# All of the second layer's adaLN modulation vector computed during the first layer's MLP

### What does this kernel compute?

```python
def adaln(cond, w_mod, b_mod):
    m = jax.nn.silu(cond) @ w_mod + b_mod
    return jnp.split(m, N_MOD, axis=-1)

def trunk_layer(x, cond, attend, ...):
    shift1, scale1, gate1, shift2, scale2, gate2 = adaln(cond, w_mod, b_mod)
    h = rms_norm(x, norm1_g) * (1.0 + scale1) + shift1
    u = h @ w_in
    ...
    y = jnp.concatenate([y_pool, y_hy, y_na], axis=-1) @ w_out
    x = x + gate1 * y
    h = rms_norm(x, norm2_g) * (1.0 + scale2) + shift2
    x = x + gate2 * (jnp.square(jax.nn.relu(h @ w_up)) @ w_down)
    return x, k, v
```

### Which lines change?

The slabs 8 to 23 of the second layer leave its attention stages, whose lists of steps become empty for l == 1. The first layer's tail now has a slab after every 8 of the first 192 products of the MLP (fg 0, 1 and 2), where it had one after every 16 of the first 128. POOL issues the loads in the new order, between its squares and its weight loads, still with two buffers. The additions of b_mod for all three parts stand after fg 2 on DVE, which there waits for slab 23, and the attention of layer 1 neither adds them nor makes PE wait for them. Layer 0 is computed with its own slabs where they were.

```diff
--- before.py
+++ after.py
@@ -899,6 +899,8 @@
             sl0, steps = 8, (6, 10, 14, 18, 22, 26, 30, 34, 54, 60)
         else:
             sl0, steps = 18, (8, 16, 24, 32, 54, 60)
+        if l == 1:
+            sl0, steps = 24, ()
         A.reset(markB)
         sq = [A.s(f"sq{i}", [128, 512], BF16) for i in range(2)]
         rs = [A.s(f"rs{i}", [128, 512], F32) for i in range(2)]
@@ -1135,7 +1137,7 @@
                     pe_slab(slabs, l, sl0 + steps.index(s))
                 if 36 <= s < 52 and s % 4 == 0:
                     tr(0, (s - 36) // 4)
-            if hh == 1:
+            if hh == 1 and l == 0:
                 pe.wait_ge(*at("modv", l, 2))
             for g in range(4):
                 tr(1, g)
@@ -1705,8 +1707,8 @@
                         m = pe.matmul(BANK[n % 4], lhsT=ring[r % 4][:, k, (fc % 4) * 128:(fc % 4 + 1) * 128],
                                       rhs=hT[:, k, blk(b)], start=(k == 0), stop=(k == 7))
                     m.then_inc(*sig("up", l, fg, n))
-                    if not last and fg < 2 and n % 16 == 15:
-                        pe_slab(slabs, l + 1, fg * 4 + n // 16)
+                    if not last and fg < 3 and n % 8 == 7:
+                        pe_slab(slabs, l + 1, fg * 8 + n // 8)
                     if fg == 0 and n == 3:
                         N2.pe_sum(3, by)
                 for n, (dc, b) in enumerate(group(fg, "down")):
@@ -1722,8 +1724,8 @@
                     m.then_inc(*sig("down", l, fg, n))
                     if fg == 3 and not last and dc == 3 and b >= 1:
                         N1.pe_sum(b - 1, by)
-                    if not last and fg < 2 and n % 16 == 15:
-                        pe_slab(slabs, l + 1, fg * 4 + 2 + n // 16)
+                    if not last and fg < 3 and n % 8 == 7:
+                        pe_slab(slabs, l + 1, fg * 8 + 4 + n // 8)
             if not last:
                 N1.pe_sum(3, by)
 
@@ -1783,7 +1785,9 @@
                     if fg == 3 and not last and b >= 2:
                         N1.dve_scale(b - 2, dc)
                 if fg == 2 and not last:
-                    dve_modulation(l + 1, 0)
+                    dve.wait_ge(*at("slab", l + 1, 23))
+                    for part in range(3):
+                        dve_modulation(l + 1, part)
             if not last:
                 for b in (2, 3):
                     for k in range(8):
@@ -1816,8 +1820,8 @@
                         pool.wait_ge(*at("down", l, fg - 1, place(fg - 1, "down", 7, b)))
                     pool.tensor_tensor(out=actT[:, fc, blk(b)], in0=rl[n % 2][:, :], in1=rl[n % 2][:, :],
                                        op=ALU.mult).then_inc(*sig("sqr", l, fg, n))
-                    if not last and fg < 2 and n == 17:
-                        load_slab(slabs, l + 1, fg * 4 + 2, 0)
+                    if not last and fg < 3 and n % 8 == 1 and n > 1:
+                        load_slab(slabs, l + 1, fg * 8 + n // 8 + 1, 0)
                     if n == 17 and 1 <= fg < 3:
                         load(fg * 4 + 4)
                 if fg == 0:
@@ -1826,14 +1830,13 @@
                         prefetch("pool", l + 1)
                 if fg < 3:
                     load(fg * 4 + 5)
-                    if not last and fg < 2:
-                        load_slab(slabs, l + 1, fg * 4 + 3, 0)
+                    for x in range(5, 7 if not last else 5):
+                        load_slab(slabs, l + 1, fg * 8 + x, 0)
                     load(fg * 4 + 6)
-                    if not last and fg == 0:
-                        load_slab(slabs, l + 1, 4, 0)
+                    for x in range(7, 10 if not last else 7):
+                        if fg * 8 + x < 24:
+                            load_slab(slabs, l + 1, fg * 8 + x, 0)
                     load(fg * 4 + 7)
-                    if not last and fg == 0:
-                        load_slab(slabs, l + 1, 5, 0)
 
         def sp_tail():
             if not last:
```

### What does the profiler show before the change?

The page is one execution under the profiler, slowest core; times in us unless marked ns, Lnnn a source line. Parts: engine busy times, 40 slices in busy tenths (PEclk is TensorE's granted clock), DMA queues, the critical chain, the costliest instruction groups (busy, mean ns, idle before and its releaser), DMA issues.

```text
span 2476.3 us, 37979 instructions; the slowest of 8 cores (2450.3 to 2476.3 us)
## 1 busy us (share of the span) xinstructions
PE 2085.7 (84%) x12464; PEld 1046.4 (42%) x12464; DVE 1040.6 (42%) x1670; ACT 938.9 (38%) x1528; POOL 773.5 (31%) x762
## 2 busy tenths in 40 slices
PE   4587978696857888999999786787777789999999
PEld 1132354454434533444444363544345334444444
DVE  4534653444556943203031523534587451221303
ACT  3244367667611036232313546676501162112120
POOL 1023537051024613251514044240065304233240
PEclk7598989798879999999999888988899899999999
DMA  9678454927174560745240048554374502222213
GB/s 197 139 221 245 129 115 118 135 83 124 26 185 134 166 94 7 142 84 139 51 99 1 1 100 137 100 118 78 81 234 143 104 1 35 35 39 40 43 17 136
DMA packets 207891, 252.39 MB, mean 102 GB/s; under 512 B 11158, under 2 KB 160951, under 8 KB 206263
## 3 DMA queue, kind: packets, MB, share of 16 engines
q0 software_dynamic: 105056, 75.32, 22.4%
q1 hardware_dynamic: 98040, 143.20, 18.5%
q10 hardware_dynamic: 4608, 31.46, 3.9%
HBM read 267.58 MB, written 57.67 MB: 131 GB/s over the span
## 4 chain that ended last, share of the span: by engine, by line
PE 62%; DMA 11%; DVE 8%; issue 7%; ACT 7%; POOL 2%; POOLq 1%; SPq 1%; ACTq 0%; DVEq 0%
PE ps L1720 17%; PE ps L1705 17%; DMA slab<-w_mod 6%; PE ps L925 4%; PE ps L1692 4%; PE ps L1329 4%; PE ps L480 3%; PE ps L940 2%; PE ps L1446 1%; DMA oddt<-oddt 1%; PE ps L805 1%; POOLq L225 1%; ACT hT L350 1%; DMA ebx<-biasbank 1%; PE ps L1084 1%
## 5 line engine op out<-in xcount | busy, mean ns | idle before, releaser
L1780 DVE SCALAR_TENSOR_TENSOR xT<-ps,modv,xT 128x512 f32<-128x512 f32 x256 | 192.2, 751 | 662.4 <-PE ps L1720 662.4
L1705 PE MATMUL ps<-hT,wr 128*128 128x512 bf16 x2048 | 449.1, 382 | 17.4 <-ACT rl L1748 17.4
L1720 PE MATMUL ps<-yT,wr 128*128 128x512 bf16 x2048 | 444.1, 379 | 0.0
L1817 POOL TENSOR_TENSOR yT<-rl 128x512 bf16<-128x512 bf16 x256 | 265.2, 1038 | 321.9 <-ACT rl L1748 321.7
L1748 ACT ACTIVATE rl<-ps 128x512 bf16<-128x512 f32 x256 | 152.4, 597 | 489.7 <-PE ps L1705 478.8
L1705 PEld LDWEIGHTS ps<-hT,wr 128*128 128x128 bf16 x2048 | 200.9, 98 | 262.8 <-issue 25.7
L1720 PEld LDWEIGHTS ps<-yT,wr 128*128 128x128 bf16 x2048 | 200.1, 98 | 240.7
L1165 ACT ACTIVATE PT<-ps 128x576 bf16<-128x576 f32 (+7 forms) x256 | 156.3, 637 | 44.2 <-PE ps L1084 41.3
L1185 DVE TENSOR_TENSOR PT<-PT,ebt 128x576 bf16<-128x576 bf16 (+7 forms) x256 | 112.7, 449 | 142.6 <-ACT PT L1165 140.0
L925 PE MATMUL ps<-hT,wnext 128*128 128x512 bf16 x512 | 126.8, 392 | 7.0 <-POOLq L225 2.7
L1692 PE MATMUL ps<-yT,wo 128*128 128x512 bf16 x512 | 117.1, 391 | 17.3 <-POOLq L225 17.3
(11 more groups left out here) (181 smaller groups left out, 3063.9 us busy)
## 6 DMA issues: line engine op xcount, KB each, us to landing
slab<-w_mod POOLq DMA_DIRECT2D x40, 512.0 KB, 12.5
fr<-fwdE SPq DMA_DIRECT2D x64, 256.0 KB, 4.4
kb<-khat SPq DMA_DIRECT2D x64, 256.0 KB, 3.7
fr<-invE SPq DMA_DIRECT2D x64, 256.0 KB, 3.8
wr<-w_up POOLq DMA_DIRECT2D x16, 1024.0 KB, 10.5
wr<-w_down POOLq DMA_DIRECT2D x16, 1024.0 KB, 8.7
ebx<-biasbank ACTq DMA_DIRECT2D x16, 960.0 KB, 9.4
etab<-ebx ACTq DMA_DIRECT2D x16, 960.0 KB, 7.0
```

The source lines that it names most:

```text
L1705: m = pe.matmul(BANK[n % 4], lhsT=ring[r % 4][:, k, (fc % 4) * 128:(fc % 4 + 1) * 128], rhs=hT[:, k, blk(b)], start=(k == 0), stop=(k == 7))
L1720: m = pe.matmul(BANK[n % 4], lhsT=ring[r % 4][:, fc, (dc % 4) * 128:(dc % 4 + 1) * 128], rhs=actT[:, fc, blk(b)], start=(fc == 0), stop=(f ...
L1780: dve.scalar_tensor_tensor(out=xT[:, dc, blk(b)], in0=BANK[n % 4], scalar=modv[:, l, 40 + dc:41 + dc], in1=xT[:, dc, blk(b)], op0=ALU.mult ...
L1817: pool.tensor_tensor(out=actT[:, fc, blk(b)], in0=rl[n % 2][:, :], in1=rl[n % 2][:, :], op=ALU.mult).then_inc(*sig("sqr", l, fg, n))
```

### How long did it take before?

| | before |
| --- | --- |
| measured time (median of 3) | 2486.18 us |
| profiled execution, its own time | 2477.89 us |
| its span, slowest core | 2476.3 us |
| spans of the eight cores | 2450.3 to 2476.3 us |
| mean granted TensorE clock by core | 0.916 to 0.923 |
| PE busy | 2085.7 us (84%) |
| DVE busy | 1040.6 us (42%) |
| ACT busy | 938.9 us (38%) |
| POOL busy | 773.5 us (31%) |

### What did the forecast say?

The prediction took slab-load waits to bound the second layer's attention and TensorE the first layer's MLP. A gain of 34 us less a cost of 6 gave 28 us net, so 2458 us, range 2447 to 2472.

### What happened to the run time?

Change in run time: -0.71%.

The changed kernel took 2468.72 us in the median, against 2485.47 us of the kernel before in the same comparison: a ratio of 0.9929, with a 95% interval of 0.9907 to 0.995. That is faster by 17 us, inside the range of the prediction, but the predicted gain was 28 us.

A forecast was written before the change was run, and what follows sets the result against it.

The forecast's parts named there:

- Attention is limited by slab loads, not by TensorE: Second layer's attention: TensorE stands until slab loads land, with waits of 18.06, 14.19, 15.55 and 6.51 us among smaller ones.
- The two attention stages shrink to 60 us each, a gain of 38, counted as 34: Second layer's attention: scores fall from about 81 and 77 us to some 60 each, saving 38, counted as 34.
- 49 us for 54 steps: Second layer's attention: a stretch without slabs ran 0.9 us a step, so 54 steps need about 49 us.
- The allowance for cores with shorter waits: Attention gain counted as 34 us, not 38, for first steps on a slow clock and cores with shorter waits.
- A slab in the MLP costs 0.38 us, 16 of them 6 us: First layer's MLP: each added slab lengthens TensorE's gapless stream by 0.38 us, sixteen by 6 us.
- A slab has 27 us between the release of its buffer and its use, which the loads should meet: First layer's MLP: loads should land within the 27 us, and GpSimd has slack for 16 more issues.
- The way to the other side: First layer's MLP: late weight load or square stops TensorE, 3 us at 16 slabs, 48 us, about 2506; slower: chance 0.04.
- The predicted 34 - 6: Whole kernel: 34 us gained in the second layer's attention less 6 us of slabs in the first layer's MLP, net 28.

### Why the prediction had the direction right and the gain too large

The cause of the measured outcome: the second layer's attention lost its slab work (a slab is a load of 512 KB of w_mod and the 16 matmuls on it), which was worth 26.4 us in the mean of the cores (23.1 of them the waits for loads), and 15.3 us of that were given back in the first layer's MLP, where 16 more slabs cost 6 us of TensorE's time and one of them, slab 5, was waited for by up to 9.5 us. The kernel went from 2485.5 to 2468.7 us. With that one slab load issued ahead of the burst of weight loads it stood behind, and everything else as in the changed kernel, the MLP stage, which had taken 497 to 505 us by core, took 493, and the kernel took 2457.1 us, where the kernel before had 2480.9 in the same comparison.

1. *Attention is limited by slab loads, not by TensorE.* Right. With all slab matmuls kept in the old kernel's attention and only their loads taken away, the two stages took 66.6 and 66.8 us in the mean, against 80.1 and 76.4.

2. *The two attention stages shrink to 60 us each, a gain of 38, counted as 34.* The stages came to 65 us, on every core within 1 us. The rate was right: in the changed kernel the exponentials of one head, 16 steps, began 14.2 us after those of the head before (1543.65, 1557.89 and 1572.12 us on core 7), 0.89 us a step. All 64 steps at that rate are 57 us, so that 60 left 3 for the rest. (The prediction had 49 us for 54 steps, and no time for the other ten.) The ends took 8: the first head needed 15.0 us, at a granted clock of 0.70 in its first 10 us, and between the start of the last exponential (about 1585 us) and the next projection (1592) nothing hides the last products, the division and the transposes. The lengths of before were read from round ends too: 82.6 and 77.0 us, start to start, where the prediction had 81 and 77. On core 7 the gain was 18.0 + 12.1 = 30.1 us, and on the mean core 26.4. The allowance for cores with shorter waits was in the right direction and too small: on core 0 TensorE's waits for slabs were 16.0 us in the kernel before, against 23.7 on core 7. This term came out 7.6 us smaller than the 34 counted.

3. *A slab in the MLP costs 0.38 us, 16 of them 6 us.* Right as the price of the matmuls. With no wait on a load the stage was 492.9 us, and 487.0 + 16 x 0.38 is 493.1.

4. *A slab has 27 us between the release of its buffer and its use, which the loads should meet.* This is the step that failed. It was argued from the time that is there, with no landing time beside it. Slab 5 was the exception: its buffer comes free at the end of the first up group, where POOL first issues a weight load (1 MB), the prefetch of w_in (512 KB) and another weight load (1 MB), all within 3 us. On core 7 the slab was issued 4 us after its buffer came free, 24 us before its use was due. It landed after 26.1 to 33.3 us, by core, and the waits were 2.4 to 9.5 us. The sum for core 7 closes: 16 x 0.38 = 6.1 us for the slabs, 9.5 us of waiting, 2.0 us for the slower matmuls after it (15.80 instead of 13.84 us), together 17.6, and the stage grew from 487.0 to 504.6 us. The trace of before had the warning: behind the same burst a slab took 24.6 to 32.1 us to land, by core, in a schedule in which it had about twice the time.

5. *Why that load was so slow*, on which the prediction had no step. It has two parts: what stands ahead of it in its own queue, and what ScalarE's queue moves meanwhile (the loads and stores of the bias tables). Issued ahead of the burst, slab 5 landed in 6.0 to 9.9 us and was not waited for. With only the prefetch taken out of the burst it landed after 28.0 us on core 7 instead of 33.3, and the wait was 3.3 us there and 0 to 4.6 on all cores. With the bias tables moved away, and the burst untouched, it landed within 22.2 us on any core, and was not waited for. So either part taken away as a whole ends the wait, and neither alone explains the 33 us. The Trainium skill, in "DMA: Bandwidth & Descriptors", section "Issuing engines are not separate DMA queues", says that transfers started by different engines run on the same 16 DMA engines and interleave. The run with the tables moved away agrees: the weight loads of the burst landed in 14.7 us instead of 20.8 on core 7. A kernel with both parts taken away was not tried, and why slab 5 landed in 26.1 us on core 0 and in 33.3 on cores 5 and 7 stays open.

6. *The way to the other side, as the prediction named it: a late load stops TensorE in the MLP, where nothing hides it, 3 us at each of 16 slabs.* The mechanism was named rightly, and it took 9 us of the gain in the mean of the cores, a little more than the overrated gain in attention did. It came at one slab instead of 16, and so cost at most 11.5 us with its slower clock, on core 7, instead of 48.

Net: 26.4 - 15.3 = 11 us from the three stages themselves, and about 3 more from the projections, the Hyena stage and pooling beside them, which nothing here explains. The predicted 34 - 6 was missed by 8 us in the first term and by 9 in the second. That the medians moved by 17 us and not by these 14 is not accounted for: the time up to the first layer's MLP, which the change leaves alone, differs by some us from core to core and from one execution to the next (919 to 940 us on the cores of before), and the slowest core is one that came late to it. By the 14 us alone the time would have been about 2471 us, at the upper end of the range (2472): that it fell inside with room to spare is in part luck.

### What carries over to other kernels?

Moving work from a stage that waits on loads into one that is limited by TensorE pays the difference between the waits and the bare price of the work (here 26 against 6 us), but only if every load keeps its time in the new place. Check each load for what is issued just before it in the same queue, at its worst landing time in the trace and not at the median: one load of 24 behind a burst cost 11.5 us on the core that waited longest, about twice the price of all 16 added slabs. Where a burst can't be avoided, put the load with the nearest use first; here one load moved gave back 9 us of the stage in the mean of the cores, and 12 on those that had waited longest.

### What did the runs show of the hardware that was not expected?

- The end of a load's issue says nothing of its landing: GpSimd was busy for 0.9 us with issuing slab 5, which landed 33.3 us after the start of the issue. The Trainium skill, in "Perfetto Trace Analysis", section "DMA Instruction — SWDGE (GPSIMD)", says the same, that the profiled end there is when the descriptors are written and not when the data has moved; the trace agrees.
- A 512 KB slab load, which reads 1 MB of f32 and writes bf16, landed in 5.6 us when nothing else was moving, in 7.9 us in the median of the 24 slabs of the changed MLP, and in 33.3 us behind 2.5 MB of other loads (counted as written) with the tables of ScalarE's queue on the same engines, all on core 7.
- Sixteen matmuls of one column cost TensorE 0.38 us in a running stream at full granted clock, 24 ns each, and 0.56 us right after the wait, at a granted clock of 0.52.
- A wait of 9.5 us was followed by 2.0 us of further loss: the granted clock was 0.52 over the first 4 to 5 us behind it, and 64 matmuls took 15.80 us instead of 13.84.
